# A ring of gathered expert rows that grows from six to nine buffers part of the way through

## The edit

From slot 224 (tile 2, step 2, first slot) the ring has nine rows: three more are laid over the regions `x` and `h` of the arena, which are 6144 floats of a partition together. `HOME` gives the row of each slot, `BEFORE` the last slot that had the same row, and `NTH_LOAD` how many loads that row has had. Ahead of slot 224 GpSimd waits for the last copy of tokens and the last query product of the second group. Everything else, the order of the work too, is as it was.

```diff
--- before.py
+++ after.py
@@ -36,6 +36,7 @@
 STEP0 = (0, 4, 12, 20, 28)
 WB = 256
 NW, NUV, NDIAG, NBANK = 3, 6, 4, 6
+NEXTRA = 3
 PAIRS = TOPK // 2
 
 CHOICE_PLACES, DENSE_PLACES = 32, 88
@@ -212,6 +213,25 @@
 
 ROWS = TOPK * sum(TILE_STEPS)
 NTH_ROW = [sum(on_vector(r) == on_vector(s) for r in range(s + 1)) for s in range(ROWS)]
+
+
+FREED = slot_of(2, 2, 0)
+
+
+def row_homes():
+
+    free, homes = list(range(NUV)), []
+    for slot in range(ROWS):
+        if slot == FREED:
+            free = list(range(NUV, NUV + NEXTRA)) + free
+        homes.append(free[0])
+        free = free[1:] + free[:1]
+    return homes
+
+
+HOME = row_homes()
+BEFORE = [max([n for n in range(slot) if HOME[n] == HOME[slot]], default=None) for slot in range(ROWS)]
+NTH_LOAD = [sum(HOME[n] == HOME[slot] for n in range(slot + 1)) for slot in range(ROWS)]
 
 
 def values_at(t, i, j):
@@ -367,7 +387,7 @@
             sem(x) for x in ("ms_done", "conv_done", "sqrt_done", "scan_done", "gy_done",
                              "pooled_done", "exp_done", "centered"))
         dve_step, coef_done, idx_done, rates_done = (sem(x) for x in ("dve_step", "coef_done", "idx_done", "rates_done"))
-        uv_in = [sem(f"uv_in{i}") for i in range(NUV)]
+        uv_in = [sem(f"uv_in{i}") for i in range(NUV + NEXTRA)]
         dots_done, gelu_out, weight_done, diag_done, pe_rows, dve_rows = (sem(x) for x in (
             "dots_done", "gelu_out", "weight_done", "diag_done", "pe_rows", "dve_rows"))
         v_tile, v_read, yfin, ysq, ymean, ystd, yready, tails, out_done = (sem(x) for x in (
@@ -402,11 +422,18 @@
 
             return view[:, :, 0:NS].rearrange("p k (b t) -> p k b t", b=SB)
 
+        extra = arena[:, place["x"]:place["x"] + NEXTRA * 2 * D].rearrange("p (a d) -> p a d", a=NEXTRA)
+
+        def home(slot):
+
+            n = HOME[slot]
+            return uv_rows[:, n, :] if n < NUV else extra[:, n - NUV, :]
+
         def u_row(slot):
-            return uv_rows[:, slot % NUV, 0:D]
+            return home(slot)[:, 0:D]
 
         def v_row(slot):
-            return uv_rows[:, slot % NUV, D:]
+            return home(slot)[:, D:]
 
         block = ctx.enter_context(nc.Block())
 
@@ -478,13 +505,17 @@
                         pool.wait_ge(idx_done, 4 * t + 1 + 4 * i // TILE_STEPS[t])
                     for k in range(TOPK):
                         slot = slot_of(t, i, k)
-                        if slot >= NUV:
-                            old = slot - NUV
+                        if slot == FREED:
+
+                            pool.wait_ge(ready["tok"], nth(("tok", 4, 3)))
+                            pool.wait_ge(ready["q"], nth(("q", 1, 15)))
+                        old = BEFORE[slot]
+                        if old is not None:
                             pool.wait_ge(dve_rows if on_vector(old) else pe_rows, NTH_ROW[old])
                         pool.indirect_dma_start(
-                            out=uv_rows[:, slot % NUV, :], out_offset=None, in_=A["expert_uv"],
+                            out=home(slot), out_offset=None, in_=A["expert_uv"],
                             in_offset=bass.IndirectOffsetOnAxis(ap=idx_of(t)[:, i * TOPK + k:i * TOPK + k + 1], axis=0),
-                        ).then_inc(uv_in[slot % NUV], 16)
+                        ).then_inc(uv_in[HOME[slot]], 16)
 
 
         @block.tensor
@@ -1233,7 +1264,7 @@
             def dot(t, i, k):
                 slot = slot_of(t, i, k)
                 row = u_row(slot)
-                dve.wait_ge(uv_in[slot % NUV], 16 * (slot // NUV + 1))
+                dve.wait_ge(uv_in[HOME[slot]], 16 * NTH_LOAD[slot])
                 V.tensor_tensor_reduce(out=row, in0=row, in1=h2_rows(t), scale=1.0, scalar=0.0, op0=ALU.mult, op1=ALU.add,
                                        accum_out=dots[:, k:k + 1]).then_inc(dots_done, 1)
```

## What the kernel has to compute

```python
def one_block(xb):
    q = (xb @ w_q).reshape(PEER_BLOCK, PEER_HEADS, 2, PEER_DHALF)
    s = jnp.einsum('nhpd,hpkd->nhpk', q, keys)
    top_s, top_i = lax.top_k(s, PEER_TOPK)
    cand = top_s[:, :, 0, :, None] + top_s[:, :, 1, None, :]
    cand_idx = top_i[:, :, 0, :, None] * PEER_NKEYS + top_i[:, :, 1, None, :]
    ...
    best_s, best_j = lax.top_k(cand, PEER_TOPK)
    idx = jnp.take_along_axis(cand_idx, best_j, axis=-1)
    gsm = jax.nn.softmax(best_s, axis=-1)
    act = jax.nn.gelu(jnp.einsum('nd,nhkd->nhk', xb, expert_u[idx]))
    wts = (gsm * act).astype(xb.dtype)
    return jnp.einsum('nhk,nhkd->nd', wts, expert_v[idx])
```

## The kernel as it stood

| | before |
|---|---|
| median of 3 runs | 2196.28 us (2193.6 to 2199.93) |
| profiled execution | 2195.12 us, span 2193.3 us |
| busy, share of span | PE 76%, DVE 70%, ACT 21%, POOL 32% |
| DMA moved | 730.08 MB, mean 333 GB/s |
| of it gathers (q0) | 604.02 MB, 70.2% of 16 engines' time |
| chain that ended last | PE 37%, DMA 24%, DVE 23%, issue 10% |
| idle of POOL before its gathers of tiles 2 to 4 | 634.2 us, 516.5 of it ended by PE's adding matmul |

### One profiled run, no edit

How to read it: one execution, slowest core, us unless ns; L and a number is a source line. 1 busy time by engine, 2 the same in 40 slices (tenths; PEclk the granted TensorE clock), 3 DMA queues, 4 the chain that set the end, 5 groups by cost and what they waited for, 6 DMA issues and landing times.

```text
span 2193.3 us, 16524 instructions
## 1 busy us (share of the span) xinstructions
PE 1674.3 (76%) x5012; PEld 877.3 (40%) x5012; DVE 1528.5 (70%) x3429; ACT 466.5 (21%) x1250; POOL 702.3 (32%) x581
## 2 busy tenths in 40 slices
PE   8999977799978999979596556566655667666665
PEld 3699964344434455545252222222222222222221
DVE  2351248999977656658857888868787767767666
ACT  1061023222266420132211111112011111111111
POOL 0000013233322333223333343343433444445442
PEclk9999988999989999989798887788788899998898
DMA  8766578899878899969888998999898999999996
GB/s 276 251 200 218 195 246 319 329 340 352 309 275 290 313 363 378 351 245 377 330 323 331 356 348 344 359 369 381 327 354 336 374 412 403 420 413 413 404 408 282
DMA packets 203475, 730.08 MB, mean 333 GB/s; under 512 B 12957, under 2 KB 125991, under 8 KB 129521
## 3 DMA queue, kind: packets, MB, share of 16 engines
q0 software_dynamic: 82944, 604.02, 70.2%
q1 hardware_dynamic: 119190, 123.92, 17.4%
q10 hardware_dynamic: 1252, 1.09, 0.2%
HBM read 725.92 MB, written 3.06 MB: 332 GB/s over the span
## 4 chain that ended last, share of the span: by engine, by line
PE 37%; DMA 24%; DVE 23%; issue 10%; ACT 3%; POOL 2%; DVEq 0%; SPq 0%; ACTq 0%; POOLq 0%
DMA t_uv_rows<-in_expert_uv,t_arena 22%; PE bank L563 19%; PE v_sum L645 13%; PE bank L519 4%; DVE t_acc L1253 3%; DVE t_uv_rows L1237 3%; DMA t_uv_rows<-in_expert_uv,t_idx 2%; POOL t_uv_rows L484 2%; DVE t_diag L1261 1%; DVE t_arena L1210 1%; DVE t_arena L1211 1%; DVE t_arena L1212 1%; DVE t_arena L1155 1%; DVE t_arena L1156 1%; DVE t_arena L1159 1%
## 5 line engine op out<-in xcount | busy, mean ns | idle before, releaser
L645 PE MATMUL v_sum<-t_uv_rows,t_diag 128*128 128x512 f32 (+1 forms) x1536 | 855.1, 696 | 468.6 <-DVE t_diag L1261 468.4
L645 PEld LDWEIGHTS v_sum<-t_uv_rows,t_diag 128*128 128x128 f32 (+1 forms) x1536 | 307.0, 214 | 962.7 <-DVE t_diag L1261 661.7
L484 POOL DMA_INDIRECT t_uv_rows<-in_expert_uv,t_arena x384 | 464.5, 1210 | 634.2 <-PE v_sum L645 516.5
L1237 DVE CUSTOM_DVE_ANT_0 t_uv_rows<-t_uv_rows,t_arena 128x1024 f32<-128x1024 f32 x384 | 470.1, 1224 | 263.6 <-DMA t_uv_rows<-in_expert_uv,t_arena 259.1
L563 PE MATMUL bank<-t_arena,t_weights 128*128 128x192 f32 (+1 forms) x2560 | 642.2, 410 | 1.3 <-issue 0.9
L563 PEld LDWEIGHTS bank<-t_arena,t_weights 128*128 128x128 f32 x2560 | 453.4, 192 | 196.7 <-issue 47.3
L484 POOL DMA_INDIRECT t_uv_rows<-in_expert_uv,t_idx x192 | 237.4, 1236 | 831.9 <-PE v_sum L645 417.9
L821 ACT ACTIVATE t_gelus<-t_dots 128x1 f32<-128x1 f32 x576 | 115.4, 202 | 1402.8 <-DVE t_dots L1237 1402.6
L1237 DVE CUSTOM_DVE_ANT_0 t_uv_rows<-t_uv_rows,t_tok 128x1024 f32<-128x1024 f32 x192 | 234.9, 1224 | 99.7 <-DMA t_uv_rows<-in_expert_uv,t_idx 97.1
L1253 DVE SCALAR_TENSOR_TENSOR t_acc<-t_uv_rows,t_wts,t_acc 128x1024 f32<-128x1024 f32 x187 | 239.6, 1281 | 1.7 <-ACT t_wts L826 1.7
L1261 DVE TENSOR_SCALAR t_diag<-t_ident,t_gelus,t_arena 128x128 f32<-128x128 f32 x288 | 99.0, 344 | 3.6 <-ACT t_gelus L821 3.6
(11 more groups left out here) (162 smaller groups left out, 966.5 us busy)
## 6 DMA issues: line engine op xcount, KB each, us to landing
t_weights<-in_w_in SPq DMA_DIRECT2D x40, 1024.0 KB, 5.9
t_weights<-in_w_ada SPq DMA_DIRECT2D x24, 1024.0 KB, 5.6
t_weights<-in_w_q SPq DMA_DIRECT2D x16, 1024.0 KB, 5.6
t_weights<-in_w_branch_a SPq DMA_DIRECT2D x8, 1024.0 KB, 7.0
t_weights<-in_w_branch_b SPq DMA_DIRECT2D x8, 1024.0 KB, 5.3
t_weights<-in_w_out SPq DMA_DIRECT2D x8, 1024.0 KB, 6.8
t_uv_rows<-in_expert_uv,t_arena POOLq DMA_INDIRECT x384, 8.6
t_weights<-in_keys_t SPq DMA_DIRECT2D x20, 256.0 KB, 7.3
```

The costliest lines, as they stand in the source:

```text
L484: pool.indirect_dma_start(out=uv_rows[:, slot % NUV, :], out_offset=None, in_=A["expert_uv"], in_offset=bass.IndirectOffsetOnAxis(ap=idx_o ...
L645: ins = nc.tensor.matmul(v_sum[0:m, half], scaled, v_row(slot)[:, half], start=opens, stop=False)
L1237: V.tensor_tensor_reduce(out=row, in0=row, in1=h2_rows(t), scale=1.0, scalar=0.0, op0=ALU.mult, op1=ALU.add, accum_out=dots[:, k:k + 1]).t ...
```

## A guess before measuring

VectorE was taken to bound the first stretch from 1206 us, the DMA the second to 1750 us and, already full, the rest. 29 plus 35 gives 64 us, less some 8 us: 2140 us, 8 in 10 between 2118 and 2170 us.

## On the chip

Run time went down by 4.0%.

| | before | after |
|---|---|---|
| median | 2197.73 us (4 runs, 2193.6 to 2199.93) | 2109.63 us (4 runs, 2107.18 to 2114.01) |
| ratio | | 0.9603, 95% interval 0.9587 to 0.9618 |
| profiled execution | 2195.12 us, span 2193.3 us | 2111.49 us, span 2109.7 us |
| busy, share of span | PE 76%, DVE 70%, POOL 32% | PE 79%, DVE 72%, POOL 33% |
| DMA moved | 730.08 MB, mean 333 GB/s | 730.08 MB, mean 346 GB/s |

The kernel issues the same 16524 instructions and moves the same bytes.

What follows compares the result with a forecast made beforehand.

Steps and rivals of the forecast that it cites:

- 29 us saved up to 1450 us: From 1206 us, 244 us long: VectorE becomes the limit, 205 us of work plus gaps, say 215 us.
- 35 us from there to 1750 us: Up to 1750 us, 300 us long: the DMA is the limit, say 265 us.
- 8 us taken off for choices that come too close together: Deduction of some 8 us from the 64 us that the two stretches up to 1750 us give.
- nothing after: After 1750 us, where VectorE makes no more choices: DMA already full at share 1.01 and 411 GB/s, no gain.
- The slots that took 244 and 300 us before: The two stretches between 1206 and 1750 us, forecast at 215 and 265 us.
- the two parts up to 1750 us: The stretches of 244 and 300 us from 1206 us on, with 85 and 107 MB to move.
- the forecast's 411 GB/s: DMA rate between 1750 and 2100 us; at it, the bytes of 1206 to 1750 us need 207 and 261 us.
- the first part: The 244 us from 1206 us on: VectorE the limit, say 215 us, 29 us saved.
- the second part: The 300 us up to 1750 us: DMA the limit, say 265 us, 35 us saved.
- The other side that it named: 0.92 share from VectorE's order of dots and diagonals; nine rows only queue longer, 2196 us stays; within 0.3%: 0.06.

## Afterwards

### Why the prediction named the right cause and too small a gain

**The main cause** is that three more gathers in flight keep the DMA queue filled while VectorE works on a choice of experts. With six rows, the 176 rows that have choices among them took 529.64 us at a DMA share of 0.92 and 354 GB/s; with nine they took 455.39 us at 1.01 and 415 GB/s. With the choices of tiles 3 and 4 taken out of the kernel before, six rows took 455.86 us too, so the choices are what the short ring lost most of its time to. With the rows in the same nine places, but only six in flight, the kernel took 2198.5 us in one run, the time of before: the place and the added wait do nothing.

**What was right.** The prediction said that a choice stops VectorE from writing diagonals, that TensorE then frees no row and GpSimd issues none, that the DMA runs thin and VectorE later waits for it. The trace shows each link: a choice of 5.5 us, 6.91 us without an issue, and then up to 2.30 us of idle before a dot. VectorE's waits for landing rows in this stretch fell from 87.4 us to 18.2 us (11.3 us for rows of the old ring, 6.9 us for the three new ones).

**What was wrong: three terms of the sum, all of them too cautious.** It forecast 29 us saved up to 1450 us of the kernel before, 35 us from there to 1750 us, 8 us taken off for choices that come too close together, and nothing after: 56 us, hence 2140 us. 2109.63 us were measured, outside its range of 2118 to 2170 us. In the profiled pair 83.6 us were saved. The slots that took 244 and 300 us before took 206.9 and 260.1 us after (read at the starts of VectorE's dot products, one for each slot, between two of them by interpolation): 37.1 and 39.9 us saved with nothing to take off, and 6.4 us more came behind them.

1. *The DMA was taken to be full at a share of 1.01, with 411 GB/s as its ceiling, and so nothing was expected after 1750 us.* This is the step that failed. 411 GB/s is an average over short dips: in stretches of 10 us the kernel before moved 418 GB/s or more in 18 of 37 and less than 400 GB/s in 9, and with nine rows from slot 400 on it moved 419 to 424 GB/s in all of them. The share hardly shows the dips; it read 0.98 to 1.01 over stretches of 100 us at 395 to 422 GB/s. With the nine rows only from slot 400 on, where no choices are left, the kernel was 21 us faster by the medians (14 to 30 us by the interval), and the slots behind 400 took 440.20 us against 451.07 us in the traces. With the choices of tiles 3 and 4 left out, nine rows beat six by 21.9 us (one run each), about half of it before slot 400 and half after, and took 456.3 us for the two parts up to 1750 us, where the forecast's 411 GB/s gave 468 us. About a quarter of the 88.1 us is this steadier rate. The Trainium skill says in "Perfetto Trace Analysis" (Identifying the Most-Contended Engine) that for the DMA one should go by the bandwidth used and not by occupancy, since 16 engines make occupancy misleading. The traces agree: between 395 and 422 GB/s the share moved only from 0.98 to 1.01. The Trainium skill's "DMA: Bandwidth & Descriptors" (Where 436 GB/s comes from) puts the ceiling of the SBUF ports at 435 GB/s, of which the 422 GB/s of nine rows would be 97%, an estimate. The same section of the Trainium skill has transfers from HBM bound at about 358 GB/s; there the measured 422 GB/s disagree. No run here shows the ceiling itself.
2. *VectorE was taken for the limit of the first part, at 205 us of work plus 10 us of gaps.* VectorE did come close to full, but so did the DMA, and the gaps were smaller: between 1250 and 1400 us of the kernel after VectorE was busy for 48.92, 48.79 and 48.98 of 50 us, at 407 to 417 GB/s. The part took 206.9 us instead of 215, and the second part 260.1 us instead of 265.
3. *Some 8 us were taken off for choices that come too close together.* Choices do still cost something with nine rows, 10.7 us over the two parts (206.9 + 260.1 against 456.3 us without the choices). But the sum already had 12 us above its 468 us of transfer, in the 215 and the 265 us, so its 8 us came on top of an allowance that was enough: 20 us where 10.7 were measured.

**The other side that it named**, that nine rows would only queue longer in the DMA, is half true and cost nothing. Behind slot 400 the median from issue to landing went from 8.6 to 16.1 us, about three rows of 2.5 us, and the stretch gained only 10.61 of 451.07 us with it.

**How much depth is needed.** With seven rows the kernel took 2137.7 us: the first added row brought 56.5 us, the two others together 28 to 32 us more (by the times themselves, or by what each kernel gained on its own runs of before). A part of a gap that is covered once isn't won again.

**Left open.** What starts a dip of the rate behind slot 400, where VectorE makes no choices. In one of them GpSimd had waited 4.69 us for TensorE's add before its issue at 1829.18 us, and the rate from 1830 to 1840 us was 360 GB/s; but VectorE had waited for rows ahead of that, so this shows how the short ring carries a dip on and not where it comes from. That the dips go with the number of gathers in flight, and neither with the place of the rows nor with VectorE's choices, the runs do show: with six rows in flight in the nine places the rate lay below 400 GB/s in 14 of 38 stretches of 10 us, with six rows and without the choices in 21 of 82, and with nine rows, where the choices are over, in none. Nor is the size of this gain settled better than 10 to 30 us: the stretch behind slot 400 took 451 to 460 us with six rows from trace to trace.

### What to carry to other kernels

Where one engine issues transfers into a ring and another frees its rows, look for the idle time of the consumer some microseconds after each of its bursts of other work, and try a ring that holds enough landed and travelling rows for the longest burst: here one more megabyte brought 56.5 us, and three brought 88.1 us. Buffers that die part of the way through the kernel are room for it. And don't take a DMA share of 1.00, or the average rate beside it, for a ceiling: compare the rate with the best that short stretches of the same trace show. The kernel before reached 423 GB/s in some stretches of 10 us and 360 GB/s in others, which could be seen before the change.

### What the runs showed of the hardware that was not expected

- The DMA share stood at 0.98 to 1.01 over 100 us while the rate of the same gathers, 1 MB each, was 395 GB/s in one run and 422 GB/s in another with three more in flight. Even in stretches of 10 us below 400 GB/s it read 0.97 to 1.01 in the kernel before.
- Gathers of 1 MB by one queue held 419 to 424 GB/s in every stretch of 10 us for 360 us, with about six of nine rows issued and not yet read by a dot; with about three of six the rate reached the same values in half of the stretches and fell to 360 GB/s between them.
- VectorE was busy for 48.98 of 50 us, by 128 instructions (1350 to 1400 us of the kernel after), 20 of them dots on rows that had just been gathered; it waited for none of these rows.
- The kernel before gave times that spread over 26 us (2185.53 to 2211.68 us in 11 runs); with nine rows from slot 400 on, on the same chip, 6 runs lay within 5.1 us. Four other runs of the kernel before lay within 6.3 us, so it is not shown that the depth narrows the spread.
